# Expert output products that walk their 512 columns by turns from two halves

**Trace summary.** The page is one execution under the profiler, slowest core; times in us unless marked ns, Lnnn a source line. Parts: engine busy times, 40 slices in busy tenths (PEclk is TensorE's granted clock), DMA queues, the critical chain, the costliest instruction groups (busy, mean ns, idle before and its releaser), DMA issues.

```text
span 2712.2 us, 45529 instructions
## 1 busy us (share of the span) xinstructions
PE 2632.8 (97%) x18456; PEld 2395.3 (88%) x18456; DVE 1705.9 (63%) x2680; ACT 1373.9 (51%) x1713; POOL 191.1 (7%) x130
## 2 busy tenths in 40 slices
PE   8999999899999999999999999999999999999997
PEld 7869889699798999999999888987999999999886
DVE  5657456465456799755555565566899655555665
ACT  5455443654354569744444444444568644444442
POOL 0210000400000600000000000002500000000000
PEclk9999999999999999999999999999999999999999
DMA  6316552155535436766565675524456766666672
GB/s 221 109 67 217 195 213 94 63 190 190 191 125 193 156 139 239 291 226 223 207 226 202 244 266 201 182 87 142 141 186 234 278 219 224 213 214 227 221 273 83
DMA packets 74415, 516.05 MB, mean 190 GB/s; under 512 B 8272, under 2 KB 8544, under 8 KB 18592
## 3 DMA queue, kind: packets, MB, share of 16 engines
q1 hardware_dynamic: 58576, 424.70, 44.2%
q0 software_dynamic: 10208, 43.45, 4.6%
q10 hardware_dynamic: 5488, 45.91, 4.1%
HBM read 474.19 MB, written 39.85 MB: 190 GB/s over the span
## 4 chain that ended last, share of the span: by engine, by line
PE 86%; DVE 9%; ACT 2%; issue 1%; POOL 1%; DMA 1%; ACTq 0%; POOLq 0%; DVEq 0%
PE lin L1608 17%; PE lin L1610 17%; PE lin L1609 17%; PE m L1609 9%; PE m L1608 9%; PE m L1610 9%; PE m L2145 4%; DVE lo L976 2%; PE m L1727 1%; POOL w L1550 1%; PE m L1748 1%; PE m L2124 0%; PE m L1760 0%; DVE x L1207 0%; PE m L2044 0%
## 5 line engine op out<-in xcount | busy, mean ns | idle before, releaser
L976 DVE TENSOR_TENSOR lo<-raw,hi 128x2048 fp32r<-128x2048 f32 x357 | 817.8, 2296 | 634.8 <-ACT hi L466 633.7
L466 ACT ACTIVATE hi<-raw 128x2048 fp32r<-128x2048 f32 x403 | 769.9, 1913 | 474.4 <-PE m L1610 334.3
L1608 PE MATMUL lin<-xh,hi 128*128 128x256 f32 x3376 | 955.8, 283 | 17.3 <-DVE lo L976 10.1
L1609 PE MATMUL lin<-xl,hi 128*128 128x256 f32 x3376 | 936.6, 277 | 0.0
L1610 PE MATMUL lin<-xh,lo 128*128 128x256 f32 x3376 | 936.3, 277 | 0.0
L1608 PEld LDWEIGHTS lin<-xh,hi 128*128 128x128 f32 x3376 | 637.2, 189 | 26.0 <-DVE lo L976 11.2
L1609 PEld LDWEIGHTS lin<-xl,hi 128*128 128x128 f32 x3376 | 637.5, 189 | 3.6 <-issue 1.0
L1610 PEld LDWEIGHTS lin<-xh,lo 128*128 128x128 f32 x3376 | 636.7, 189 | 0.0
L1608 PE MATMUL m<-hi,ah 128*128 128x512 f32 x1024 | 398.8, 389 | 0.0
L1609 PE MATMUL m<-lo,ah 128*128 128x512 f32 x1024 | 398.8, 389 | 0.0
L1610 PE MATMUL m<-hi,al 128*128 128x512 f32 x1024 | 398.6, 389 | 0.0
(11 more groups left out here) (356 smaller groups left out, 2917.6 us busy)
## 6 DMA issues: line engine op xcount, KB each, us to landing
raw<-stream SPq DMA_DIRECT2D x403, 1024.0 KB, 4.8
gate_table<-stg ACTq DMA_DIRECT2D x16, 2048.0 KB, 10.7
g<-gate_table POOLq DMA_DIRECT2D x32, 1024.0 KB, 8.1
rows<-rows ACTq DMA_DIRECT2D x4, 1024.0 KB, 7.6
memh<-mem_turned_scratch POOLq DMA_DIRECT2D x3, 1024.0 KB, 5.1
meml<-mem_turned_scratch POOLq DMA_DIRECT2D x3, 1024.0 KB, 8.2
x_scratch<-x ACTq DMA_DIRECT2D x2, 1024.0 KB, 4.2
x<-x_scratch ACTq DMA_DIRECT2D x2, 1024.0 KB, 7.2
```

What stands on the lines that cost most here:

```text
L466: act.activation(HI[i % SLOTS][:], RAW[:, i % SLOTS, :], ACT.Copy).then_inc(hi_ready, 1)
L976: dve.tensor_tensor(low_part(i), RAW[:, i % SLOTS, :], HI[i % SLOTS][:].bitcast(F32), ALU.subtract).then_inc(lo_ready, 1)
L1608: pe.matmul(out_, ah, bh, start=first, stop=False, **kw)
L1609: pe.matmul(out_, ah, bl, start=False, stop=False, **kw)
```

**Old kernel.**

| what | value |
|---|---|
| time, median of 3 runs | 2713.89 us (2713.81 to 2717.58) |
| span of the profiled execution, recorded without a time of its own | 2712.2 us |
| TensorE products busy | 2632.8 us, 97% of the span |
| TensorE weight loads busy | 2395.3 us, 88% |
| VectorE busy | 1705.9 us, 63% |
| ScalarE busy | 1373.9 us, 51% |
| mean granted TensorE clock | 0.993 |
| memory traffic | 516.05 MB, 190 GB/s |

**Reference program.**

```python
def _peer(x, w_q, sub_keys, u, v):
    ...
    expert = idx_a * PEER_N_KEYS + idx_b
    gate = jax.nn.softmax(best_s, axis=-1)
    def block(args):
        xb, eb, gb = args
        h = jnp.einsum('td,thkd->thk', xb, u[eb], preferred_element_type=jnp.float32)
        a = (jax.nn.gelu(h, approximate=False) * gb).astype(xb.dtype)
        return jnp.einsum('thk,thkd->td', a, v[eb])
    ...
```

**Modification.** Each expert output product takes its 512 moving columns, and the 512 sums it adds to, in another order: a run of 4 columns (layer 0) or 16 columns (layer 1) from the first half of 256, then the same run of the second half, and so on. The same column of the panel meets the same sum, and the weights are as before.

```diff
+                def by_turns(t):
+
+                    return t.rearrange("p (h b q) -> p b h q", h=2, q=(4, 16)[l])
+
                 def expert_out(i, s, it=0, per=8, first=False):
...
-                                ins = three(M[2 * tt + n][:], AH[s % 2][:, m], AL[s % 2][:, m], vh[:, bi, c], vl[:, bi, c], first and bi == 0, False, skip_group_check=True)
+                                ins = three(by_turns(M[2 * tt + n][:]), AH[s % 2][:, m], AL[s % 2][:, m], by_turns(vh[:, bi, c]), by_turns(vl[:, bi, c]),
+                                            first and bi == 0, False, skip_group_check=True)
```

**After the run.** New time over old: 1.0205, so slower.

The kernel takes 2770.19 us, the median of four runs (2766.03 to 2772.21), beside 2715.73 us for the kernel before (now the median of four runs): a ratio of 1.0205 with a 95% interval of 1.019 to 1.0219, about 54 us slower. The profiled execution took 2772.21 us with a span of 2770.0 us.

What follows compares the result with a forecast made beforehand. The prediction took TensorE alone to bound the output panels, so the sum was 3,072 times the change per product. With likeliest no change, 0 us, it forecast 2714 us, range 2704 to 2800 with 8 chances in 10.

Steps and rivals of the forecast that it cites:

- likeliest case: Expert output products read and add by turns at an unchanged pace: 0 us, 2713.9 us; chance 0.52 of within 0.2%.
- a rule of one cycle for each jump: In the output products, each short-run jump costs a clock cycle: 82 us for runs of 4, 20 us for runs of 16.
- The bound: In the output panels TensorE alone sets the pace, about 696 us; any change per product is paid in full 3,072 times.
- the nearest rows say that jumps are cheap: Recurrence value products, stepped or in one run of 64, take 1.15 us per 32; score products also hold one pace.
- The slower case: Jumps in the output products cost time: about 2816 us, or 2755 for 4-element runs alone at half that; chance 0.33.
- The faster case: Output products lose a 13.3 ns address stall by taking turns: up to 41 us, 2673 us; chance 0.15 of over 0.2%.

**Why the prediction was right, and where its likeliest case failed.**

The measured 2770.19 us lies in the predicted range of 2704 to 2800 us, but the likeliest case, 2714 us and no cost, failed: the kernel is 54 us slower, a case to which the prediction gave a chance of 0.33. The range held in part by luck: its upper end came from a rule of one cycle for each jump, which the runs contradict.

**The bound was right.** The prediction said that TensorE alone sets the pace in the output panels, so that every nanosecond of a product is paid 3,072 times. The two layers' stretches of output panels grew by 36.1 and 19.6 us, which is 55.7 of the 57.8 us that the span grew; 1,536 x 23.33 ns + 1,536 x 13.33 ns = 56.3 us by the products' pace, which was 226.7 ns and is 250.0 ns in layer 0 and 240.0 ns in layer 1.

**The main cause is TensorE's reads of the panel from SBUF by turns.** SBUF is the memory that holds the panels, and PSUM the one that holds the sums. With the reads alone by turns the kernel took 2767.00 us and its products 250.0 and 240.0 ns, as with the whole change (2770.19 us); with the sums alone by turns it took 2716.44 us beside 2712.25 for the kernel before (ratio 1.0004, 0.9991 to 1.0017), and its products 226.7 ns, as before.

**The step that failed is "the nearest rows say that jumps are cheap".** The forecast took no cost per product as the likeliest case, because short products of the recurrence, which write or read with steps, kept one pace at every step: 32 value products in 1.15 us, 32 score products in 2.00 us. Half of that reading held: jumps in the sums are free, in runs of 4 and of 16. The other half said nothing on reads. A score product has 64 columns behind a weight load of 128 columns, and one starts about 56 ns after another ((2.00 - 0.27) / 31), while 64 columns at 226.7 ns per 512 need 28 ns. These are the score products of the first level, which read every second element alone, and of the seventh, which read 64 columns in one run (the row that the prediction went by, at 62.58 us, is the second level's, which reads in runs of two):

```profile
56.59 2.00 PE L1727 MATMUL m<-qs,ks 64*128 64x64 f32 x32
...
93.12 2.00 PE L1727 MATMUL m<-qs,ks 64*128 64x64 f32 x32
```

One run of 64 is no faster than 64 single elements, so the order of reading does not set the pace there. That the weight load does is likely, since the value products, with a load of 64 columns, start every 30 ns, but no run shows it. A read that is slower by the tenth measured here, about 31 ns by this estimate, stays hidden under 56 ns. The prediction said that these rows bound the cost only loosely, and still took zero from them. In the output panels 512 columns run behind a weight load of 128 columns, and the slower reads show in full.

**The slower case took in the outcome, by a rule that is wrong.** One clock cycle for each jump gave 53 ns for the 128 runs of 4 and 20 us in all for the runs of 16, about 2816 us, and half of the price on the short runs alone gave 2755; the measured 2770.19 lies between. The runs of 16 cost 13.3 ns, 32 cycles for 32 runs and 20.5 us, as that rule has it; the runs of 4 cost 23.3 ns, not 53. That the rule fits one of them is luck: in other orders of reading, runs of 64 jump 8 times for nothing, runs of 8 jump twice as often as runs of 16 for 3.3 ns more, and 128 runs of 4 that step by 32 bytes instead of 1,024 cost 4.4 ns.

**The faster case did not come.** It hoped that the 13.3 ns by which 512 columns at 226.7 ns exceed 512 cycles at 2.4 GHz were a stall of the addresses that taking turns removes. None of the eight orders of reading that were measured went under 226.7 ns, and neither did the sums by turns.

**Other explanations.** The granted clock is 1.00 in the output stages before and after. No other engine's traffic and no transfer is needed for the price. In layer 0, over a stretch of 35 us with VectorE and ScalarE starting and stopping, the products follow each other at 250.0 ns throughout. In the last 9 us of layer 1 VectorE, ScalarE and GpSimd run nothing and the DMA engines move nothing, and 36 products still take 8.64 us, 240.0 ns each. This is the stretch's row (from and to, length, then busy us and instructions of TensorE, its weight loads, VectorE, ScalarE and GpSimd; granted clock, DMA share, GB/s), and then its timeline:

```profile
2745.00:2754.00 9.00, 9.00 (x39) 7.15 (x38) 0.00 (x0) 0.00 (x0) 0.00 (x0) 1.00 0.00 0
```

```profile
2745.22 0.40 PE L1610 MATMUL m<-hi,al 128*128 128x512 f32 x1
...
2753.86 0.40 PE L1610 MATMUL m<-hi,al 128*128 128x512 f32 x1
```

The stepped form of the instruction has no price of its own: with reads and sums by turns in runs of 64 it has the same form, and a product took 226.7 ns.

The Trainium skill, page "Advanced Engine Details and Errata", section "SBUF Cachelines", gives lines of 16 bytes and says that accesses which stay on one line run at full performance, with two hits on it enough to hide the latency. Runs of 4 float32 are 16 bytes; read as that rule, they should have cost nothing, and the measured 23.3 ns at 1,024 bytes contradict it. The Trainium skill, page "Advanced Engine Details and Errata", section "PSUM Cachelines", says "Any non-contiguous AP significantly slows down matmuls" (an AP is an access pattern); sums by turns at a ratio of 1.0004 contradict the word any. The Trainium skill, page "Advanced Engine Details and Errata", section "PSUM Cachelines", also asks that every two consecutive elements lie together, and as the sums that were varied here go in runs of 4 or more, no run tests that.

**What stays open** is the rule behind the prices of the reads. The price depends on which addresses follow each other. It does not grow with the distance: with runs of 16, 512 bytes cost 4.4 ns while 128 and 1,024 bytes cost 13.3. Distance is not the only thing that differed, as the reading went through 4 parts of the panel at 512 bytes, 16 at 128 and 2 at 1,024 before it turned back. An arrangement of SBUF in parts that can't be read twice in quick succession might act like this, but no run shows it; each order was tried in one layer, and no run takes the weight load away, which loads while the products run.

**What to carry to other kernels.**

Keep the moving operand of a wide product (the one whose columns it walks) contiguous, or in runs of 64 float32, which cost nothing in the one order tried: here jumps within it cost up to a tenth of the product, by an amount that depends on the addresses. If an order has to be changed, change it where the sums are written, which was free here in runs of 4 and 16 float32, or in the layout of the weights in memory: a panel stored by turns and read in order cost nothing either. And before a row is taken as the price of an access pattern, see what paces that row: the short products behind a weight load showed nothing of their reads here.

**What the hardware showed that was not expected.**

- A contiguous product of 512 float32r columns, with its weight load beside it, takes 544 cycles at 2.4 GHz (226.7 ns from start to start), 17 for each 16 columns, and none of the orders tried went below it.
- Reads in runs of 16 float32 cost 13.3 ns per product at 128 and at 1,024 bytes from run to run, but 4.4 ns at 512 bytes.
- The sums, added by turns between two halves that lie 1,024 bytes apart in PSUM, in runs of 4 and of 16, cost nothing: 226.7 ns per product.
- At 1,024 bytes the price of runs of 16, 8 and 4 is 32, 40 and 56 cycles: 24 cycles and a quarter of one per run. Runs of 32 (24 cycles) and of 64 (none) do not lie on that line.
